# Chunk stage of a hybrid decoder step: VectorE's order of the two starting triangles and the sample operations

## What was changed

In VectorE's program of the chunk stage, `start(n + 1)` is moved from behind `sample(n, 0)` to ahead of `start_turned(n + 1)`. No operation is added or removed, and no other engine's program is touched.

```diff
                     add("T3", n, w.T)
                     add("TT3", n, w.TT)
                 if B:
+                    start(n + 1)
                     start_turned(n + 1)
                 sample(n, 0)
-                if B:
-                    start(n + 1)
                 sample(n, 1)
                 if before:
                     add_second("O", "O2", n - 1, r[:, :, chunk[n - 1].cols])
```

## The computation

```python
def step(S, inp):
    r_t, d_t, k_t, v_t, kk_t, a_t = inp
    sa = jnp.einsum('bhij,bhj->bhi', S, -kk_t)
    S = S * d_t[:, :, None, :] + sa[..., None] * (kk_t * a_t)[:, :, None, :] + v_t[..., None] * k_t[:, :, None, :]
    return S, jnp.einsum('bhij,bhj->bhi', S, r_t)
s_T, o = lax.scan(step, s0, (r, decay, k, v, kk, a))
```

## Where the time went without the edit

| | before |
|---|---|
| median of three runs | 2424.0 us |
| the profiled execution's own time | 2422.2 us |
| its span | 2420.4 us |
| PE busy | 2130.2 us (88%) |
| DVE busy | 914.0 us (38%) |
| ACT busy | 547.3 us (23%) |
| POOL busy | 554.7 us (23%) |
| a window of 27.00 us in the chunk stage, 404 to 431 us, about one step: PE busy | 24.71 us |
| the same window: DVE busy | 20.53 us |

### Profiler output for the unedited kernel

One profiled execution on the slowest core, in us unless ns is written; L12 is line 12 of the kernel. 1 busy time (PEld: TensorE's weight loads), 2 busy tenths in 40 slices (PEclk: granted clock), 3 DMA queues, 4 the chain that ended last, 5 costly groups with the idle time before them and its releaser, 6 DMA issues. The chain is left out here.

```text
span 2420.4 us, 40128 instructions
## 1 busy us (share of the span) xinstructions
PE 2130.2 (88%) x16169; PEld 1363.8 (56%) x16169; DVE 914.0 (38%) x2029; ACT 547.3 (23%) x1175; POOL 554.7 (23%) x564
## 2 busy tenths in 40 slices
PE   3899979988969999699989994999998788899995
PEld 3678878985733333388856662454454466333333
DVE  4618257744132222221256652333433413122225
ACT  1322023321111111010035441433333201111110
POOL 0005022311013233112123333424320000223320
PEclk8999999997979999899989996999999889899996
DMA  1232140012449999422300006443445635599962
GB/s 57 77 98 69 34 163 30 21 44 68 174 175 395 371 373 364 138 80 79 97 7 1 1 2 207 152 171 111 150 157 160 189 89 230 222 372 388 377 237 111
DMA packets 176312, 377.64 MB, mean 156 GB/s; under 512 B 45014, under 2 KB 109078, under 8 KB 150127
## 3 DMA queue, kind: packets, MB, share of 16 engines
q1 hardware_dynamic: 135966, 316.92, 35.7%
q0 software_dynamic: 37888, 50.70, 6.2%
q10 hardware_dynamic: 2272, 7.46, 0.8%
HBM read 467.29 MB, written 47.88 MB: 213 GB/s over the span
## 5 line engine op out<-in xcount | busy, mean ns | idle before, releaser
L1614 PE MATMUL banks<-slots,work 128*64 128x512 f32 x1536 | 342.3, 598 | 0.3 <-DMA slots<-in_moe_wup,overflow_weight_rows 0.2
L2855 PE MATMUL banks<-slots 128*128 128x508 f32 x512 | 243.1, 600 | 17.5 <-ACT slots L2949 17.5
L1614 PEld LDWEIGHTS banks<-slots,work 128*64 128x64 f32 x1536 | 106.4, 138 | 202.6 <-issue 200.8
L2949 DVE COPY slots<-banks 64x256 f32<-64x256 f32 x256 | 108.1, 422 | 211.6 <-PE banks L2795 209.0
L2766 POOL DMA_INDIRECT slots<-in_cache_kv,work x128 | 129.6, 1012 | 220.7 <-PE banks L2795 115.4
L1640 PE MATMUL banks<-slots,work 128*64 128x512 f32 x768 | 175.3, 598 | 3.6 <-DVE work L1901 3.6
L503 PE MATMUL banks<-slots,work 128*128 128x260 f32 x768 | 173.8, 385 | 0.0
L503 PEld LDWEIGHTS banks<-slots,work 128*128 128x128 f32 x768 | 144.5, 190 | 28.0 <-issue 6.6
L2058 PE MATMUL banks<-slots,work 128*128 128x260 f32 x640 | 147.5, 390 | 3.2 <-POOL work L2040 3.2
L1891 DVE SCALAR_TENSOR_TENSOR work<-banks,job_lists,work 128x256 f32<-128x256 f32 x48 | 32.2, 672 | 311.1 <-ACT work L1700 311.1
L2949 ACT COPY slots<-banks 64x256 f32<-64x256 f32 x256 | 93.7, 366 | 231.8 <-PE banks L2795 229.6
(11 more groups left out here) (504 smaller groups left out, 3213.7 us busy)
## 6 DMA issues: line engine op xcount, KB each, us to landing
slots<-in_moe_wgate SPq DMA_DIRECT2D x32, 2048.0 KB, 14.1
slots<-in_moe_wup SPq DMA_DIRECT2D x32, 2048.0 KB, 43.8
slots<-in_moe_wdown SPq DMA_DIRECT2D x32, 2048.0 KB
slots<-in_cache_kv SPq DMA_DIRECT2D x128, 256.0 KB, 3.2
slots<-expert_result_rows SPq DMA_DIRECT2D x8, 1024.0 KB, 8.0
slots<-o_sample_win SPq DMA_DIRECT2D x8, 1024.0 KB, 14.7
o_sample_win<-in_cache_win SPq DMA_DIRECT2D x1, 8176.0 KB
work<-in_w_kv SPq DMA_DIRECT2D x12, 512.0 KB
```

The lines of the kernel that those rows point to most:

```text
L1614: last = mm(c.bank[v][SEAT * j:SEAT * j + SEAT, :], xt[v][:, k, SEAT * j:SEAT * j + SEAT], weights.gate_up_of[2 * s + j][:, k], start=(k = ...
L2855: last = mm(H[v][:, 0:KVH * NCMP_S], s.w1[:, v, j, :], s.xt[v][:, :, j % 8, j // 8:j // 8 + NCMP_S], start=(j == 0), stop=(j == 15))
L2949: last = copy(s.xt[v][HD * a:HD * a + HD, q:KVH:2, :, 16 * d:16 * d + 16], src[HD * q:HD * q + HD, a])
```

## Expected

The prediction took TensorE to bound the kernel. About 0.9 us from six steps and 1.4 us from the opening step summed to 2.3 us, or 0.1%, giving 2421.7 us, between 2415 and 2426.

## On the chip

The edit hardly moved the run time (+0.33%).

The changed kernel is slower: 2430.18 us median of nine runs (2424.85 to 2434.28), against 2422.29 us for the kernel before in the same rounds. The ratio is 1.0033, with a 95% interval of 1.002 to 1.0046. It was forecast at 2421.7 us.

What follows compares the result with a forecast made beforehand.

Steps and rivals of the forecast that it cites:

- the wait ahead of the state change: TensorE's wait on `start`, 13.4 us in six steps, would go; TensorE would wait at T4 for O2's bank instead.
- The 1.4 us forecast for the opening: In the pipeline's opening step, `start` ends earlier by the two operations ahead of it: about 1.4 of 3.7 us gained.
- the term for the contention: `start`'s second operation, 1.00 us beside GpSimd's work, may shrink: 0 to 0.3 us in each of six steps, about 0.9 us.
- The rival on the slower side: Sample operations beside GpSimd's product stretch some 0.5 us a step, delaying T4: about 2426 us; slower by over 0.3%, 0.04.

## Afterwards

### Why the prediction was wrong

**The main cause.** The kernel got slower because the new order puts a VectorE operation with two operands in SBUF beside GpSimd's join for level 5 (a product with a mask, L1061), in each of the six full steps of the pipeline. In step 3 the join runs from 415.92 to 417.48 us; the sample operation starts at 416.44, ends at 418.56 and takes 2.12 us instead of 1.23 us. 1.08 us of it come after the join's end, nearly all that it needs by itself. In steps 1 to 4 and 6 it is a sample operation that is stretched (2.12 to 2.30 us), in step 5 the second operation of `start_turned` (1.73 us instead of 0.69). O2's addition stands behind it in VectorE's program, and the product T4 waits for the bank which that addition frees. With GpSimd's join put behind the addition of O2, and the new order kept, the operation takes 1.23 us again and the stretch from the first scores to the last state change takes 227.60 us, against 237.32 us for the changed kernel and 229.79 us for the kernel before; the whole time is 2420.78 us, 0.9991 of the kernel before measured along with it, where the changed kernel had 1.0033. The same later join in the old order took 2.84 us off the six full steps, against 10.19 us in the new one. So the loss goes with the collision, while the change stays in: the cause is shown.

**Where the 7.53 us of the stretch went.** The opening gained 18.63 - 17.44 = 1.19 us. Step 0 lost 1.48 us, of which a longer stop of TensorE that the trace puts down to "issue" (1.4 us where it was 0.3) is the larger part; such stops moved about in every kernel measured, with the old order too, and are not the order's. There is a collision in step 0 too (the first operation of `start_turned` takes 1.75 us instead of 0.68); what it costs there was not measured apart. From the scores to T4 steps 2 to 6 took 65.30 us instead of 62.06, that is 0.65 us a step more: the collision, 0.89 to 1.08 us, less the 0.31 us that `start` no longer pays for it. From T4 on, steps 2, 4 and 5 took the same as before, to 0.01 us, and steps 3 and 6 took 1.56 us more each: the clock. Step 1, 0.89 us longer, has a low clock in both kernels and mixes the two. The sum, -1.19 + 1.48 + 3.24 + 3.12 + 0.89, is 7.54 us.

**What held.** The prediction said that the wait ahead of the state change would go and come back ahead of T4, because T4 needs the bank of O2, four places ahead of it in the order of the banks, and VectorE frees that bank behind all the reordered operations. It did: 13.4 us in six steps became 16.7 us in six steps. With O2's addition put ahead of the other work, that wait vanished, and the next bank in the order that VectorE frees, that of Z, brought a wait of 9.3 us. And with the later join in both orders, the six full steps took 168.94 us in the new order and 169.05 us in the old one: without collisions ahead of O2's addition, the reordering is worth nothing there. The 1.4 us forecast for the opening came as a wait shorter by 1.3 us and an opening shorter by 1.19 us.

**The step that failed.** It is the term for the contention. The prediction let VectorE's sum shrink by 0 to 0.3 us a step, since `start` would no longer run beside the join (right: 0.69 instead of 1.00 us), and wrote that the sample's operation may take the contention over, as if what is taken over had the size of what is given up. It has three times the size: VectorE's sum grew, and T4 came 0.65 us a step later instead of 0 to 0.3 us earlier. `start` lost only 0.31 us because its second operation met no more than the join's end. The operation ahead of it, with an operand in PSUM, ran beside the join for its full 0.68 us and was not stretched at all. In the old order the time of the join was thus filled mostly with the one operation that it does not hold up. The new order fills it with one that it holds up until it ends. The rival on the slower side named this, but at half its size (0.5 us a step), which put it at 2426 us, the end of the range, and "slower by over 0.3%" had a chance of 0.04.

**What was left out.** The clock had no term. A wait was priced as its length; but after waits of 2.61 to 2.90 us TensorE ran its next groups of 32 instructions in 1.70 to 1.98 us instead of 1.13 us, in three of six steps, with a mean granted clock of 0.94 to 0.95 in those. In step 3 the granted clock is 1.00 during T4, 0.52 of full speed for the 3.54 us behind it (421.84 to 425.38 us), and 1.00 again after that. With 32 unused multiplications in the wait, at the same start of T4, the clock stayed at 1.00 and step 6 was 1.55 us shorter although TensorE had more to do. Waits of 2.89 and 2.93 us in steps 2 and 5 cost no clock, so whether a wait of this length does is not settled by its length alone. The kernel before has one such fall too: in its step 1 the clock was 0.60 for 4.31 us after a wait of 2.11 us ahead of the state change, while waits of 2.11 to 2.48 us in the other five steps cost none. The Trainium skill (TensorE: Matmul & The Clock Gate, What's actually happening) knows two levels for this engine, 1.2 and 2.4 GHz. The 0.52 agrees with the lower of the two.

**The collision in both directions.** The join is held up as well, but by the operation that was already running when it started. In step 3 of the changed kernel that is the second operation of `start_turned`, still at work for 0.43 us, and the join takes 1.56 us instead of 1.27. In step 5 that operation starts behind the join: it is stretched to 1.73 us, and the join beside it takes its usual time.

```profile
473.21 1.28 POOL L1061 TENSOR_TENSOR work<-work,small 128x512 f32<-128x512 f32 x1 [3.54 <-PE banks L873]
473.31 1.73 DVE L1113 TENSOR_TENSOR slots<-slots,small 128x512 f32<-128x512 f32 x1
```

So the one that starts first goes on and the other waits. The Trainium skill (Advanced Engine Details and Errata, VectorE Performance Modes) says that VectorE's second SBUF port is shared with GpSimd, and that GpSimd instructions and VectorE instructions in a two-port mode block each other; its table gives `tensor_tensor`, the operation here, no two-port mode. The trace shows the block for f32 `tensor_tensor` operations with two SBUF operands all the same: 2.12 to 2.30 us beside the join, 1.22 to 1.23 us away from it.

### What to carry to other kernels

A wait that one engine makes for another in a ring of buffers is gained only if the buffers behind it in the ring come free earlier too: look at what the next products wait for, and add up the slower engine's work up to there. When operations of VectorE are reordered, look at what GpSimd does at each moment, and leave beside its two-operand work the operations that take one operand from PSUM. Price a wait of TensorE of two to three microseconds with the products after it, not by its length alone.

### What the runs showed of the hardware

A VectorE operation on two SBUF tensors that starts while GpSimd's product runs ends about as long after that product as it takes by itself (1.08 us after its end, of 1.22), so it nearly stands still meanwhile. GpSimd's product, in turn, is held up by such an operation that was running when it started (1.56 instead of 1.27 us after 0.43 us beside it), and not by one that starts later (1.28 us). A VectorE operation with an operand in PSUM (0.68 us) showed no loss beside it. Less expected still, adding 32 unused multiplications to each full step made one step 1.55 us shorter, because the clock did not fall.
